# Two delta-rule chains in flight, half a head apart, and all output products in the last slots

### What does this kernel compute?

```python
h = rmsnorm(x, norm_w); proj = h @ w_in          # 1024 -> lru x, lru z, q, k, v, z, beta, a
y_lru = gated_rmsnorm(rg_lru(conv(lru_x)), lru_z)          # 8 heads of 128
q, k, v = split(silu(conv(qkv)))                           # 8 heads of 128; q and k l2-normalised
def step(state, xs):                                       # gated delta rule, one chunk
    v_new = u_i - w_i @ state
    o_i = (q_i * exp(gc_i)) @ state + attn_i @ v_new
    state = state * exp(g_last) + (k_i * exp(g_last - gc_i)).T @ v_new
y_dn = gated_rmsnorm(o, dn_z)
out = rmsnorm(x + concat(y_lru, y_dn) @ w_out, final_norm_w)
```

### What does the change do?

Slots become nine. In slot s the second half of head s-1 and the first half of head s run together, product by product in turn, with separate `state`, `rhs` and `wsol`, and with a PSUM bank for each of the two chains. `vo` and `kd` have three buffers for this. All output products but the last stand in slots 6, 7 and 8, five in each. The first four use whole weights, `keys` as their buffer and one full-precision product per half; the others have high and low weights as before, in the space of the normalised input, and two `y` buffers. `keep_busy` starts at slot 7 and multiplies full-precision constants instead of the high part of the input, 256 columns as before.

```diff
+LANES = 2
+HALF_NC = NC // 2
+SLOTS = NH + 1
 OUT = [
-    (0, 0, 13, 18, 1),
-    (1, 1, 1, 6, 0), (NH, 1, 10, 18, 0),
-    (NH + 1, 2, 10, 18, 1),
-    (NH + 2, 3, 10, 18, 0),
-    (NH + 3, 4, 10, 18, 1),
-    (2, 5, 1, 6, 0), (NH + 4, 5, 10, 18, 0),
-    (3, 6, 1, 6, 0), (4, 6, 7, 13, 1), (NH + 5, 6, 12, 18, 0),
-    (5, 7, 1, 6, 1), (6, 7, 5, 9, 0), (7, 7, 9, 14, 1), (NH + 6, 7, 13, 17, 0),
-    (NH + 7, NH, 0, 0, 1),
+    (0, 6, 0, 5), (1, 6, 4, 9), (NH, 6, 9, 14), (NH + 1, 6, 13, 18), (NH + 2, 6, 18, 22),
+    (2, 7, 0, 5), (3, 7, 4, 9), (NH + 3, 7, 9, 14), (NH + 4, 7, 13, 18), (4, 7, 18, 22),
+    (5, 8, 0, 5), (6, 8, 4, 9), (NH + 5, 8, 9, 14), (NH + 6, 8, 13, 18), (7, 8, 18, 22),
+    (NH + 7, SLOTS, 0, 0),
 ]
 O_UNITS = len(OUT)
 O_STEP = 1
+O_PLAIN = 4
+O_SPLIT = {4: (5, 1), 5: (6, 1), 6: (6, 3), 7: (6, 5), 8: (6, 7), 9: (7, 1), 10: (7, 3), 11: (7, 5), 12: (7, 7),
+           13: (8, 1), 14: (8, 3), 15: (8, 5)}
+O_LOAD = [2, 3, 4, 5, 4, 4, 4, 5, 6, 6, 6, 7, 7, 7, 7, 8]
 V_SPLIT = 6
...
-IDLE_FROM = (6, 15)
+IDLE_FROM = (7, 0)
...
+        def o_whole(n):
+            return keys[:, n, :]
+
+        def y_whole(n):
+            return grams[:, 0, n % 2, :]
...
+        read_ps, solve_ps, state_ps, own_ps = (
+            [pair2[:, HALF * p + i * P:HALF * p + (i + 1) * P] for p in range(LANES)] for i in range(4))
+        attn_ps = state_ps
...
+        def y_ps(n):
+            return v_ps[:, HALF * o_bank(n):HALF * o_bank(n) + P]
...
+                def load_o(n):
+                    if n < O_PLAIN:
+                        sp_eng.wait_ge(attn_done, n + 1)
+                        sp_eng.dma_start(o_whole(n), t["w_o"][o_head(n)]).then_inc(o_whole_in[n], 16)
...
+                def out_low(n):
+                    pool.wait_ge(o_high_done, n - O_PLAIN + 1)
+                    nc.gpsimd.tensor_tensor(o_lo(n), w_raw[RAWS["o", n][0]][:], o_hi(n).bitcast(F32), ALU.subtract) \
+                        .then_inc(o_low_done, 1)
...
+                def out_high(n):
+                    raw, i, _ = RAWS["o", n]
+                    act.wait_ge(w_in[raw], 16 * (i + 1))
+                    if n == O_PLAIN:
+                        act.wait_ge(projected[v_unit(NH - 2)[0]], v_unit(NH - 2)[1] + 1)
+                    elif n < 14:
+                        act.wait_ge(projected[v_unit(NH - 1)[0]], v_unit(NH - 1)[1] + 1)
+                    else:
+                        act.wait_ge(o_projected, n - 9)
+                    nc.scalar.activation(o_hi(n), w_raw[raw][:], ACT.Copy).then_inc(o_high_done, 1)
...
+                for s in range(SLOTS):
+                    for i in range(HALF_NC):
+                        beside(s, 2 * i)
+                        if s > 0:
+                            solution(s - 1, HALF_NC + i)
+                        if s < NH:
+                            solution(s, i)
+                        if s > 0 and i == HALF_NC - 1:
+                            own_read(s - 1)
+                        beside(s, 2 * i + 1)
...
+                for s in range(SLOTS):
+                    for i in range(HALF_NC):
+                        if s > 0:
+                            right_side(s - 1, HALF_NC + i)
+                        if s < NH and i > 0:
+                            right_side(s, i)
+                        beside(s, 2 * i)
+                        if s > 0 and i < HALF_NC - 1:
+                            next_state(s - 1, HALF_NC + i)
+                        beside(s, 2 * i + 1)
+                        if s < NH:
+                            next_state(s, i)
+                    if s > 0:
+                        own_sum(s - 1)
...
                 def output(n, f):
 
-                    buf, i = o_unit(n)
-                    pe.wait_ge(lo_split[buf], i + 1)
-                    pe.wait_ge(y_lo_done, n + 1)
+                    cols = slice(HALF * f, HALF * (f + 1))
                     if n == 0:
                         pe.wait_ge(lru_sig, LRU_GATE_STEPS * NH)
-                    cols = slice(HALF * f, HALF * (f + 1))
-                    for k, (y, w) in enumerate(((y_hi, w_hi), (y_hi, w_lo), (y_lo, w_hi))):
-                        mm = nc.tensor.matmul(out_ps[:, cols], y, w[buf][:, cols], start=(n == 0 and k == 0),
-                                              stop=(n == O_UNITS - 1 and k == PASSES - 1))
+                    if n < O_PLAIN:
+                        pe.wait_ge(o_whole_in[n], 16)
+                        pe.wait_ge(y_hi_done, n + 1)
+                        mm = nc.tensor.matmul(out_ps[:, cols], y_whole(n), o_whole(n)[:, cols], start=(n == 0), stop=False)
+                    else:
+                        pe.wait_ge(o_low_done, n - O_PLAIN + 1)
+                        pe.wait_ge(y_lo_done, n - O_PLAIN + 1)
+                        for k, (y, w) in enumerate(((y_hi, o_hi), (y_hi, o_lo), (y_lo, o_hi))):
+                            mm = nc.tensor.matmul(out_ps[:, cols], y[n % 2], w(n)[:, cols], start=False,
+                                                  stop=(n == O_UNITS - 1 and k == PASSES - 1))
                     if f == 1:
-                        mm.then_inc(projected[buf], 1)
+                        mm.then_inc(o_projected, 1)
...
                 def keep_busy(s, gap):
 
                     if (s, gap) == IDLE_FROM:
-                        pe.wait_ge(v_tapped, V_TAPS * NH)
-                    nc.tensor.matmul(v_ps[:, 0:2 * P], hT_hi[:, 0, 0:P], hT_hi[:, 0, 0:2 * P], start=True, stop=True)
+                        pe.wait_ge(vo_ready, 2 * NH)
+                    nc.tensor.matmul(aux[0][:, 0:2 * P], ident, consts[:, 0:2 * P], start=True, stop=True)
...
-                for h in range(NH):
-                    for k in range(NC):
-                        if k > 0:
-                            pe.wait_ge(state_ready, (NC - 1) * h + k)
-                            nc.tensor.matmul(chain_ps[0], chunk(keys[:, h, :], k), state, start=True, stop=True) \
-                                .then_inc(read_done, 1)
-                        if k == NC - 1:
-                            pe.wait_ge(y_lo_done, sum(o[1] <= h for o in OUT))
-                            nc.tensor.matmul(turn_ps[0], queries[:, h, :], state, start=True, stop=True) \
-                                .then_inc(q_read, 1)
-                        fill(h, 3 * k)
-                        if k == 0:
-                            pe.wait_ge(kd_ready, 2 * h + 2)
-                            pe.wait_ge(vo_ready, 2 * h + 2)
-                            pe.wait_ge(level_dve, LEVEL_DVE * (h + 1))
-                            pe.wait_ge(lower_zero, 3 * (h + 1))
-                            if h == 0:
-                                pe.wait_ge(lru_m, NH)
+                def read(h, k):
+                    p = lane(h)
+                    pe.wait_ge(state_ready[p], (NC - 1) * turn(h) + k)
+                    nc.tensor.matmul(read_ps[p], chunk(keys[:, h, :], k), state[p], start=True, stop=True) \
+                        .then_inc(read_done[p], 1)
+
+                def solve(h, k):
+                    p = lane(h)
+                    if k == 0:
+                        pe.wait_ge(kd_ready, 2 * h + 2)
+                        pe.wait_ge(vo_ready, 2 * h + 2)
+                        pe.wait_ge(level_dve, LEVEL_DVE * (h + 1))
+                        pe.wait_ge(lower_zero, 3 * (h + 1))
+                        if h == 0:
+                            pe.wait_ge(lru_m, NH)
+                        elif h == 1:
+                            pe.wait_ge(h_gated, NH)
                         else:
-                            pe.wait_ge(rhs_ready, (NC - 1) * h + k)
-                        nc.tensor.matmul(chain_ps[1], grams[:, h, k, :], vo[h % 2][:, 0, :] if k == 0 else rhs,
-                                         start=True, stop=True).then_inc(solved, 1)
-                        fill(h, 3 * k + 1)
-                        pe.wait_ge(w_ready, NC * h + k + 1)
-                        if k < NC - 1:
-                            nc.tensor.matmul(chain_ps[2], kd[h % 2][:, k, :], wsol, start=True, stop=True) \
-                                .then_inc(state_sum, 1)
-                        else:
-                            pe.wait_ge(o1_ready, h + 1)
-                            nc.tensor.matmul(attn_ps, attn_w[:, h, :], wsol, start=True, stop=True) \
-                                .then_inc(attn_done, 1)
-                        fill(h, 3 * k + 2)
+                            pe.wait_ge(o_ready, h - 1)
+                    else:
+                        pe.wait_ge(rhs_ready[p], (NC - 1) * turn(h) + k)
+                    nc.tensor.matmul(solve_ps[p], grams[:, h, k, :], vo[h % 3][:, 0, :] if k == 0 else rhs[p],
+                                     start=True, stop=True).then_inc(solved[p], 1)
+
+                def carry(h, k):
+                    p = lane(h)
+                    pe.wait_ge(w_ready[p], NC * turn(h) + k + 1)
+                    if k < NC - 1:
```

(143 more changed lines are left out.)

165 lines of the change are left out of this document (72 added, 93 removed).

### What did one profiled run look like?

One profiled execution on the slowest core, in us unless ns is written; L12 is line 12 of the kernel. 1 busy time (PEld: TensorE's weight loads), 2 busy tenths in 40 slices (PEclk: granted clock), 3 DMA queues, 4 the chain that ended last, 5 costly groups with the idle time before them and its releaser, 6 DMA issues.

```text
span 605.5 us, 8753 instructions; the slowest of 8 cores (596.1 to 605.5 us)
## 1 busy us (share of the span) xinstructions
PE 544.6 (90%) x3295; PEld 420.6 (69%) x3295; DVE 410.5 (68%) x704; ACT 329.6 (54%) x528; POOL 270.7 (45%) x217
## 2 busy tenths in 40 slices
PE   3569999999999989979999998999999999998883
PEld 1135778888788867657777766887877878787661
DVE  1797578877888997768989967455546464545323
ACT  3633456664566454656777574365555554554531
POOL 0765342435244549997778826062303121213340
PEclk9779999999999999999999898799999999896995
DMA  8502336643664412231212010315112320131300
GB/s 205 196 0 71 104 107 183 160 125 93 182 198 120 125 45 78 79 113 43 60 44 54 1 42 1 86 53 168 50 43 57 108 51 1 42 140 36 106 0 35
DMA packets 38457, 51.49 MB, mean 85 GB/s; under 512 B 25552, under 2 KB 27024, under 8 KB 38416
## 3 DMA queue, kind: packets, MB, share of 16 engines
q1 hardware_dynamic: 38416, 50.94, 28.9%
HBM read 47.22 MB, written 3.70 MB: 84 GB/s over the span
## 4 chain that ended last, share of the span: by engine, by line
PE 51%; DVE 19%; POOL 12%; ACT 8%; issue 5%; DMA 5%; SPq 1%; ACTq 0%; DVEq 0%; POOLq 0%
PE pp L1458 11%; PE pp L1480 11%; POOL w_lo L581 6%; PE pair L1677 4%; PE pair L1496 4%; PE pair L1797 3%; PE pp L1606 3%; DVE work L1018 3%; PE pair L1813 3%; ACT w_hi L674 2%; PE pair L1560 2%; PE pair L1818 2%; POOL dg_inv L424 2%; POOL zz L420 2%; DVE work L1100 2%
## 5 line engine op out<-in xcount | busy, mean ns | idle before, releaser
L581 POOL TENSOR_TENSOR w_lo<-w_raw,w_hi 128x1024 fp32r<-128x1024 f32 x33 | 80.9, 2452 | 158.3 <-ACT w_hi L674 158.3
L1458 PE MATMUL pp<-hT_hi,w_hi 128*128 128x512 f32 x256 | 106.5, 416 | 7.7 <-DVE hT_lo L1026 3.7
L1458 PE MATMUL pp<-hT_hi,w_lo 128*128 128x512 f32 x256 | 101.7, 397 | 0.0
L1458 PE MATMUL pp<-hT_lo,w_hi 128*128 128x512 f32 x256 | 101.5, 397 | 0.0
L581 POOL TENSOR_TENSOR w_lo<-work,w_hi 128x1024 fp32r<-128x1024 f32 x16 | 38.3, 2392 | 94.7 <-ACT w_hi L674 94.7
L863 ACT ACTIVATE work<-pair 128x128 f32<-128x128 f32 x64 | 17.8, 277 | 97.4 <-PE pair L1813 97.3
L1458 PEld LDWEIGHTS pp<-hT_hi,w_hi 128*128 128x128 f32 x256 | 48.8, 191 | 26.8 <-issue 8.0
L1480 PE MATMUL pp<-hT_hi,w_hi 128*128 128x512 f32 x128 | 56.9, 444 | 2.9 <-DVE work L1082 2.1
L674 ACT ACTIVATE w_hi<-w_raw 128x1024 fp32r<-128x1024 f32 x41 | 43.2, 1054 | 28.5 <-PE pp L1458 14.4
L1458 PEld LDWEIGHTS pp<-hT_lo,w_hi 128*128 128x128 f32 x256 | 49.1, 192 | 11.0 <-issue 1.7
L1480 PE MATMUL pp<-hT_hi,w_lo 128*128 128x512 f32 x128 | 56.4, 441 | 0.0
(11 more groups left out here) (231 smaller groups left out, 1321.2 us busy)
## 6 DMA issues: line engine op xcount, KB each, us to landing
work<-in_w_o SPq DMA_DIRECT2D x11, 512.0 KB, 3.4
grams<-in_xT SPq DMA_DIRECT2D x8, 512.0 KB, 12.3
w_raw<-in_w_k SPq DMA_DIRECT2D x8, 512.0 KB, 3.9
w_raw<-in_w_z SPq DMA_DIRECT2D x8, 512.0 KB, 5.1
work<-in_w_z SPq DMA_DIRECT2D x8, 512.0 KB, 3.4
work<-gc_rows SPq DMA_DIRECT2D x8, 512.0 KB, 6.4
w_raw<-in_w_x SPq DMA_DIRECT2D x8, 512.0 KB, 4.3
w_raw<-in_w_v SPq DMA_DIRECT2D x8, 512.0 KB, 3.8
```

The source lines that it names most:

```text
L581: nc.gpsimd.tensor_tensor(w_lo[buf][:], w_raw[RAWS[unit][0]][:], w_hi[buf][:].bitcast(F32), ALU.subtract).then_inc(lo_split[buf], 1)
L1458: mm = nc.tensor.matmul(dst[:, cols], w[buf][:, d * P:(d + 1) * P], h[:, d, cols], start=(r == 0), stop=(r == PASSES * KT - 1))
```

### What were the times without the change?

| | |
|---|---|
| Time, median of three (all) | 605.78 us (604.87, 605.78, 608.24) |
| Profiled execution | 607.28 us; span of its slowest core 605.5 us |
| Spans of the eight cores | 596.1 to 605.5 us |
| Busy, share of the span | TensorE 90%, weight loads 69%, VectorE 68%, ScalarE 54%, GpSimd 45% |
| First solve product of a chain | starts at 373.1 us |
| First solve product of the last two heads | 542.2 us and 569.9 us |
| Last attention product | 591.5 us |

### What was expected?

It took TensorE to bound the kernel where the change acts, for most of the time. 605.8 us, less 19 in slots 0 to 5, plus 14 in slots 6 to 8, gave about 601 us, range 591 to 612.

### What happened to the run time?

The kernel now needs 0.70% more time.

The changed kernel takes 611.47 us (median of 6 runs, 609.32 to 612.30) against 607.01 us of the kernel before beside it: 1.0070 times the time before, 95% interval 1.0047 to 1.0093.

The account below looks back on a forecast made before the run.

Parts of the forecast that it names:

- 19 us less in slots 0 to 5: Slots 0 to 5: 12 us for eight output products, 3 us for slot 0's half chain, some 4 us of waits.
- 14 more in slots 6 to 8: Slots 6 to 8: 60.5 us at full clock against 49 for slots 6 and 7, plus 2.5 us for falling clock.
- TensorE is busy 26.24 of 27 us, so work on it counts almost in full: Slots 2 and 3: TensorE is the limit, the chains' latency is already hidden before slot 6.
- Eight units taken out there were to give 12 us: Slots 0 to 5: eight of sixteen output products leave, each about 1.5 us with its transpose.
- 4.5 were forecast: Slot 0: half a chain less gives 3 us, and one output product less about 1.5 us.
- Forecast 22.5, 20.5 and 17.5 us: Slots 6, 7 and 8 at full clock: sums of chains, inverse levels and transposes, outputs and filler.
- the 0.95 assumed: Slots 6 to 8: half of a whole-weight output product, priced at 1.9 us for four instructions.
- 0.45 assumed: Slots 7 and 8: a filler of two 256-column instructions takes about 0.45 us; 32 fillers make 14 us.
- partly in the way: Slots 7 and 8: the two chains alone need only some 11 us, so the 14 us filler partly adds time.
- The forecast way to the slow side: Slots 6 to 8 at clock 0.83: 60.5 us become 72, about 610 us in all; chance of slower 0.30.

### Why was the prediction wrong?

The prediction was 601 us, faster by 5 (19 us less in slots 0 to 5, 14 more in slots 6 to 8), with 591 to 612 as range. The kernel became 0.7% slower, 607.0 to 611.5 us. The time lies just inside the range, the direction is wrong. By the traces the stretch from slot 0 to slot 6 lost 13.6 us, and that from slot 6 to the end of the chains gained 19.3.

**Main cause.** Output units were moved from gaps where they were nearly free to gaps where they cost their full length. In the middle slots (2, 3, 4) of the kernel before, shrinking all output products but the last to 16 of 512 columns changed next to nothing: three slots took 79.3 us instead of 79.7, at full clock. In its last slot, half an output unit in a gap made the way from one chain product to the next 1.04 us instead of 0.93. In slot 7 of the changed kernel, where two chains share the time of a round trip, the same half makes it 1.35 us instead of 0.65, and slots 7 and 8 hold twenty such halves: by these rows an estimate of 14 us. On top, TensorE waits there 3.2 us for the right sides behind VectorE's product over `zs`, which takes 2.31 and 2.40 us instead of 0.29 beside GpSimd's subtraction for a low weight.

**"TensorE is busy 26.24 of 27 us, so work on it counts almost in full": wrong for slots 0 to 5, and the first step to fail.** Eight units taken out there were to give 12 us. The kernel before with its outputs on 16 of 512 columns still took 26.5 us in each of slots 2 to 4, at full clock. Between two chain products with an output half in the gap lay 0.92 us, and 0.83 us without most of its width: the round trip through VectorE stood behind it. Busy time of pipelined products hid that. The Trainium skill says in "Perfetto Trace Analysis", section "Identifying the Most-Contended Engine", that matmul busy time is a bad measure of how near a kernel is to its limit. These traces agree: 75.99 of 79.3 us busy with the outputs small, 77.38 of 79.7 with them whole. Only where an output half shared its gap with the value projection did it cost its 0.7 us (1.72 us instead of 1.03 in slot 1); by the order of the products that is so for two of the eight units, one each in slots 1 and 5. For the new last slots, the same price of 0.7 us a half was right.

**The saving that did come has another source in part.** Slots 2 to 4 fell by 1.0 us each. With GpSimd's subtractions for the output weights cut to 16 columns, the kernel before fell by 0.7 us in the same slots, since VectorE's small operations there (0.67 us each in the mean) went to 0.22 us. What is left, about 0.3 us a slot (25.8 to 25.5), is all that the moved output unit and the two chains gave together. Slots 1 and 5, with two units less each, fell by 3.0 and 2.7 us. Slot 0, with half a chain and one unit less, gave 3.4 us, where 4.5 were forecast. The two chains brought a wait: VectorE's copy of the inverse's last level came behind the older chain's next state, and the key transposes waited 0.5 us a slot for it. With the copy one step earlier the slots took 24.7 us instead of 25.5.

**Slots 6 to 8: the parts were priced well, the waits were left out.** Forecast 22.5, 20.5 and 17.5 us, measured 23.1, 23.8 and 21.3 at full clock. Whole-weight halves are 0.87 us, close to the 0.95 assumed, and the filler is 0.43 us (0.45 assumed). Of the 7.1 us missing in slots 7 and 8, TensorE's waits are 6.2: 3.2 for the right sides at the slot starts and 3.0 for the low part of `y`. The sum took TensorE's work for the whole time of the slot.

**GpSimd's subtraction.** With it cut to 16 columns slots 7 and 8 of the changed kernel took 40.1 us instead of 45.1, and the kernel 0.9982 times the time before instead of 1.0070. The same cut in the kernel before gave 0.9966: it left the last slot at 22.1 us but took 3.6 us off the slots ahead of it. So the change did not make a new cost of 5.0 us; by the traces it made one of 3.6 us larger by 1.4. By the times it may weigh more, as with the cut in both the kernels can't be told apart; how much of the 0.7% it explains stays open.

**Filler.** It was forecast at 14 us and "partly in the way": 13.5 us of it stood there, and without it slots 7 and 8 took 40.8 us on one core instead of 45.1, the kernel 1.0011 times the time before. In the kernel before, with its outputs small, a full-precision filler in every gap left the last slot at 22.2 us: with one chain it hides in the round trips, with two it does not.

**Clock.** The forecast way to the slow side, full-width work at a clock of 0.83, is not what happened: slots 7 and 8 ran at 1.00 on all cores. The reading behind it was off as well, as before the change the last slot ran at 1.00 and only slot 6 at 0.82. In the changed kernel only slot 6 fell, to 0.81, on four cores, and cost them 4.2 us. That the time still came just inside the range was luck: the upper end was drawn for this low clock, and what filled it was 5.4 us of saving that failed to come and 5.3 us more at the end of the kernel.

**What stays open:** a run that takes only the outputs out of the new last slots, at full clock. The run meant for it, small outputs with a filler in every gap, took 42.8 us for slots 7 and 8, where 34 to 38 were expected; its fillers put back 6.5 of the 14 us that whole outputs are estimated at.

### What carries over to other kernels?

An engine that is busy all the time can still have free room, if its work stands in the gaps of a chain whose round trip is as long: look at the distance between the chain's own instructions with and without the work, and only then price the gap. The same output half cost 0.1 us in one gap and 0.7 in another. A second chain uses up the free room that the first one's gaps had. When work is moved, move its helpers in the sum too, above all what GpSimd does beside VectorE, and look at which dependent step of the chain stands behind the VectorE operation that it meets. A second chain needs a new order on every engine that serves it, not only on TensorE.

### What did the runs show of the hardware?

**A GpSimd subtraction holds VectorE up.** VectorE's product of two SBUF inputs, 128x128, takes 0.29 us alone and 2.31 us when it begins 0.17 us after a GpSimd subtraction of 2.34 us; it ends just behind it. The scaling of `zs`, one SBUF input and 0.29 us alone, took 1.04 and 1.90 us when it began within such a subtraction. Operations with an input from PSUM, such as the right side, kept their 0.35 us within one. The Trainium skill has the rule in "SBUF — State Buffer", section "SBUF: two separate sides": the port pair that the two engines share is an exclusive lock, held for the whole instruction, and an operation with two SBUF inputs takes it, as does one in a 2-port mode. The trace agrees for the product. The scaling waited in the same way; whether it ran in such a mode, no run here shows.

**Less work on TensorE can cost more than it saves.** Without filler and with small outputs, the granted clock in the kernel before fell to 0.50, the lower of the two levels (1.2 GHz), and its last slot took 28.1 us instead of 22.2; the kernel took 616.8 us against 607.2 for the kernel before beside it, with 15 of 16 output units nearly gone. With a full-precision filler in each gap and the outputs still small, the same slot stood at 1.00 and 22.2 us. In the changed kernel without filler the clock of the last two slots was 0.84 and 0.91 on core 0 with whole outputs, and 0.55 and 0.50 with small ones, so the narrower products alone lowered it. The Trainium skill says in "TensorE: Matmul & The Clock Gate", Part 1, that the throttled state is the default and that activity releases it. The runs agree with that.
